# One hybrid encoder block on eight cores: four norms by square root and reciprocal, gate row copies split around the residual, channel-mixer convolution in 512-column operations

## The chip, the cores and the metric

The kernel runs on the 8 cores of one Trainium2 chip. Every core gets all weights and computes 64 of the 512 output rows (and two rows of halo ahead of them, so 66 rows of most tiles). The cores don't talk to each other. The metric is the device time of the slowest core, in microseconds (us).

Engine names in the views: PE is TensorE, DVE is VectorE, ACT is ScalarE, POOL is GpSimd, SP is the engine that only issues transfers here.

## The reference, cut to what matters

```python
def rms_norm(x, gain):
    y = xf * lax.rsqrt(jnp.mean(xf * xf, axis=-1, keepdims=True) + EPS)
    return y * gain
...
h = modulate(rms_norm(x, norm_mix_pre[l]), sh_m, sc_m)
y = hybrid_mixer(h, ...)                     # attention heads and delta-rule heads, projected by w_out
x = x + ga_m * rms_norm(y, norm_mix_post[l])

h = modulate(rms_norm(x, norm_ffn_pre[l]), sh_f, sc_f)
y = conv_ffn(h, ...)
x = x + ga_f * rms_norm(y, norm_ffn_post[l])
...
def conv_ffn(h, w_up, conv_w, conv_b, w_down):
    u = h @ w_up                             # 2048 x 11264
    u = causal_dwconv(u, conv_w, conv_b)     # width 3, one set of three taps and a bias per column
    gate, val = jnp.split(u, 2, axis=-1)
    return (silu(gate) * val) @ w_down       # 5632 x 2048
```

All tensors are float32. The outputs of the attention heads also pass an rms_norm per head.

## The kernel before, in words

**Weights.** Every product of weights is computed in two parts. A block of weights of 1 MB (128 x 2048) is a *load*; SP issues it. Each load is cut into two *parts* of 128 x 1024. For each part ACT writes `w_hi` (a copy rounded to fp32r, L1075), DVE writes `w_lo` (the source less `w_hi`, L1540), and PE multiplies with both. `w_hi` and `w_lo` hold four parts, so ACT may start part n when PE has used part n-4 (`w_used`). From the channel mixer on, 30 of the `w_lo` parts are made by POOL (L1528, `on_pool`). The loads land in a ring of 14 places (`raw_ffn`, `raw`, `raw_y`, `y`, `x_own`); SP waits at L545 and L557 until the place's earlier load has both its `w_lo` parts, and then issues the next load into it. Landing place and order are fixed ahead: one long list.

**Order of the work.** Each engine's order is written out by hand, with semaphores between engines. After the mixer come the output projection (`out_blocks`, 16 loads of `w_out`), the residual with the norm after the mixer, the norm ahead of the channel mixer, and the channel mixer itself. That one goes over 6 blocks of columns (`FBLK`: one of 512 columns, five of 1024). For each block: 4 or 8 loads of `w_up` for the gate half (`up(p, 0)`), as many for the value half (`up(p, 1)`), and one block later as many loads of `w_down` (`down(p)`); 132 loads in all. The result of an `up` stands in PSUM with tokens on partitions; ACT copies it out (`evac_u`, L1389), PE transposes it back into the same PSUM banks (`turn_u`, L572), and then columns are on partitions.

**The convolution** (`ffn_conv`, L2063 and L2065) runs on DVE over these banks: for each 128 columns and each of the three taps one operation of 128 x 64, 48 operations for a block of 1024 columns and 24 for the first block. They are a generator; a few of them run behind each `w_lo` part, as the long loop over `ffn_load` at the end of DVE's program says. `conv_g_ready` and `conv_v_ready` release the banks to the next `up` and the tiles to `silu_g` and `hidden`. The hidden block is split again (`hid_hi` on ACT, `hidden_lo` on DVE), and `down(p)` waits for it.

**The norms.** `rsqrt` computes the reciprocal root as exp(-0.5 ln(x)) on ACT: L1079 is Ln, L1080 is Exp, and each shows a table load (ACT_TABLE_LOAD) of its own ahead of it. It is used seven times, of which the last four are: the second group of attention heads (in ACT's `attend(1, ...)`, for L1927 on DVE), the norm after the mixer (`r1_ready`, for L2018), the norm ahead of the channel mixer (`xs_ready`; here ACT also scales the identity matrix into `rdiag`, L1375 and L1376, with which PE both transposes and scales x1 at L1002), and the last one (`r3_ready`, for L2143, after which the output is stored).

**The gate rows.** `gate_rows` on PE turns the per-column gates into rows: four banks of 66 x 512. Those of the mixer are copied to `gm_row` by ACT, those of the channel mixer to `gf_row` by DVE (`ffn_gate_row`, L2006): two ahead of the residual and two behind it. PE waits for all four before L1002 writes the same banks.

**The tail.** When the last part of `w_down` is used, ACT copies the four accumulators (L1435), PE folds their halves (L1062), ACT squares (L1438), DVE multiplies with the gate row (L2137) and sums (L2139), ACT makes the reciprocal root, DVE adds to the residual (L2143), and SP stores.

Of the kernel before, what the change touches and what calls it, by code (L numbers as in the profile page):

```python
# [21 lines left out]
P = 128  # L22
T = 512
# [201 lines left out]
def build(nc, I, consts, tmask, out):  # L225
# [5 lines left out]
    with ctx:  # L231
# [62 lines left out]
        diag = y2  # L294
        u_tok = [gm_row[:, 0:1024], gm_row[:, 1024:2048]]
        ffm.close()

        acc = [ctx.enter_context(nc.psum_tensor(f"acc{b}", [P, T], F32)) for b in range(2)]
        nb = ctx.enter_context(nc.psum_tensor("nb", [P, T], F32))
        G = [ctx.enter_context(nc.psum_tensor(f"G{b}", [P, T], F32)) for b in range(5)]  # L300
# [28 lines left out]
        def cs(c, n=P):  # L329
# [17 lines left out]
            wo_evac r1_ready x1_ready x1_ss x1_sum xs_ready h2_t h2_f h2_hi_done h2_ready  # L347
# [218 lines left out]
        def _(pe):  # L566
# [499 lines left out]
        def _(act):  # L1066
# [3 lines left out]
            def hi(part):  # L1070
# [4 lines left out]
                A(part_at(w_hi, part), src_of(part), ACT.Copy).then_inc(S["hi_ready"], 1)  # L1075

# [207 lines left out]
            def attend(g, between):  # L1284
# [20 lines left out]
                rsqrt(st[0:NT, 32:36], st[0:NT, 28:32], 1.0 / HD).then_inc(S["fox_ss_ready"], 1)  # L1305
# [61 lines left out]
            rsqrt(st[0:NT, 41:42], st[0:NT, 40:41], 1.0 / D).then_inc(S["r1_ready"], 1)  # L1367
# [73 lines left out]
            rsqrt(st[0:OWN, 41:42], st[0:OWN, 40:41], 1.0 / D).then_inc(S["r3_ready"], 1)  # L1441
# [90 lines left out]
        def _(v):  # L1532
# [360 lines left out]
            def attend(g, between, meanwhile, last):  # L1893
# [31 lines left out]
                v.wait_ge(S["fox_ss_ready"], g + 1)  # L1925
                yg = heads(y_fox[0:NT, g * 512:(g + 1) * 512])
# [117 lines left out]
            def ffn_conv(p, val):  # L2044
# [3 lines left out]
                dst = conv_t[val]  # L2048
                if p:
                    v.wait_ge(S["hid_f_ready"], p)  # L2050
                for half in range(n):
                    bank = up_bank(half, val)
                    v.wait_ge(S["u_turned"], up_count(p, val) + half + 1)
                    for r in range(FCONV):
                        if r:
                            v.wait_ge(S["fconv_step"], fconv_rounds)
                        for b in range(GRP):
                            col = V_FCONV + FB * val + GRP * (j0 + half) + b
                            wt = [vec[:, col + P * i:col + P * i + 1] for i in range(4)]
                            d = dst[:, (half * GRP + b) * OWN:(half * GRP + b + 1) * OWN]  # L2060
                            s_ = bank[:, b * NT + HALO - r:b * NT + NT - r]
                            if r == 0:
# [138 lines left out]
```

## Time and profile before

| what | value |
|---|---|
| runs | 1348.41, 1355.63, 1348.31 us; median 1348.41 us |
| the profiled execution | 1355.32 us, span 1353.3 us on core 3 (2.0 us lie around the span) |
| spans of the cores | 1346.6, 1342.5, 1340.9, 1353.3, 1340.3, 1348.5, 1351.7, 1343.5 us |
| DVE busy | 1041.5 us (77%), in the last 400 us nine tenths and more |
| PE busy | 1126.4 us (83%) |
| ACT busy | 681.7 us (50%) |
| POOL busy | 228.4 us (17%) |
| read from HBM by this core | 325.31 MB |

The page cuts the span into 40 slices of 33.8 us. The channel mixer takes slices 28 to 40. There DVE, PE and the DMA engines all stand at 8 or 9 tenths, so the shares alone don't tell which of them sets the pace. "Busy" of a DMA engine means that it has a packet under way, not that it moves data at its full rate; the GB/s row tells what was moved. Times below are us from the start of core 3's span.

### The profile page before, as it was taken

To read this page: it belongs to the slowest core of one execution; us is meant where nothing else is said; L and a number is where in the kernel's file an instruction comes from. 1 tells how busy PE (TensorE), PEld (TensorE's weight loads), DVE (VectorE), ACT (ScalarE), POOL (GpSimd) and SP (SyncE) were. 2 spreads that over 40 slices of the span, in tenths; PEclk is the share of its full clock that TensorE was granted. 3 is DMA by queue.
4 is the path that set the end of the run, shared out by engine and by line. 5 is a ranking of instruction groups with operands and counts; after the bars stand their busy time and mean duration, and the time that the engine had idled before them with its cause. 6 is when DMAs were issued, how large, how long until landed. Compare 5 with 4: busy or idle time off the path is not lost. (4 is left out here: it accounts for less than half of the span.)

```text
span 1353.3 us, 14621 instructions; the slowest of 8 cores (1340.3 to 1353.3 us)
## 1 busy us (share of the span) xinstructions
PE 1126.4 (83%) x5438; PEld 835.1 (62%) x5438; DVE 1041.5 (77%) x1323; ACT 681.7 (50%) x864; POOL 228.4 (17%) x154
## 2 busy tenths in 40 slices
PE   0476669798989898899888977997998989797976
PEld 0365557677867777787776765655555555554553
DVE  0578868867886866767847767587899999989896
ACT  2622226646445363422223113586776777676766
POOL 2011110021312213134211000000121222222210
PEclk9876779899999999999989888997998999999988
DMA  9898952736565554657567986899999999999991
GB/s 219 265 273 273 297 155 76 201 114 215 166 203 148 187 186 142 203 148 205 175 197 248 285 270 206 255 311 325 321 336 327 331 324 329 335 334 327 324 357 69
DMA packets 149254, 326.82 MB, mean 241 GB/s; under 512 B 6098, under 2 KB 61570, under 8 KB 142974
## 3 DMA queue, kind: packets, MB, share of 16 engines
q1 hardware_dynamic: 146560, 316.06, 72.9%
q0 software_dynamic: 2016, 5.60, 2.6%
q10 hardware_dynamic: 608, 4.23, 0.9%
q8 instruction: 43, 0.70, 0.2%
q14 instruction: 27, 0.22, 0.1%
HBM read 325.31 MB, written 0.56 MB: 241 GB/s over the span
## 5 line engine op out<-in xcount | busy, mean ns | idle before, releaser
L1075 ACT ACTIVATE w_hi<-raw 128x1024 fp32r<-128x1024 f32 x164 | 169.2, 1053 | 151.9 <-DMA raw<-w_in 125.7
L1540 DVE TENSOR_TENSOR w_lo<-raw,w_hi 128x1024 fp32r<-128x1024 f32 x160 | 205.7, 1300 | 40.7 <-ACT w_hi L1075 39.9
L1540 DVE TENSOR_TENSOR w_lo<-raw_ffn,w_hi 128x1024 fp32r<-128x1024 f32 x159 | 213.2, 1365 | 16.7 <-ACT w_hi L1075 15.7
L1075 ACT ACTIVATE w_hi<-raw_ffn 128x1024 fp32r<-128x1024 f32 x176 | 183.9, 1057 | 68.3 <-PE acc L1033 26.7
L591 PE MATMUL acc<-x_hi,w_hi 128*128 128x512 f32 x416 | 173.9, 418 | 10.3 <-DVE w_lo L1540 9.9
L593 PE MATMUL acc<-x_lo,w_hi 128*128 128x512 f32 x416 | 173.1, 416 | 0.0
L595 PE MATMUL acc<-x_hi,w_lo 128*128 128x512 f32 x416 | 170.7, 410 | 0.0
L1580 DVE SCALAR_TENSOR_TENSOR ada_one<-raw,cond,ada_one 128x1024 f32<-128x1024 f32 x97 | 130.1, 1342 | 25.4 <-DMA raw<-w_ada 22.6
L1049 PE MATMUL G<-w_hi,hid 128*128 128x512 f32 x176 | 81.3, 462 | 26.7 <-DVE w_lo L1540 23.0
L1500 POOL TENSOR_TENSOR work<-work,cst 128x512 f32<-128x512 f32 x48 | 74.2, 1553 | 165.3 <-PE G L621 108.4
L591 PEld LDWEIGHTS acc<-x_hi,w_hi 128*128 128x128 f32 x416 | 81.9, 197 | 29.1 <-issue 13.4
L595 PEld LDWEIGHTS acc<-x_hi,w_lo 128*128 128x128 f32 x416 | 81.5, 196 | 15.1
L593 PEld LDWEIGHTS acc<-x_lo,w_hi 128*128 128x128 f32 x416 | 81.9, 197 | 14.2 <-issue 0.5
L1528 POOL TENSOR_TENSOR w_lo<-raw_ffn,w_hi 128x1024 fp32r<-128x1024 f32 x17 | 43.4, 2555 | 241.3 <-ACT w_hi L1075 241.3
L1031 PE MATMUL acc<-w_hi,h_hi 128*66 128x512 f32 x176 | 71.6, 407 | 11.4 <-DVE w_lo L1540 8.7
L1050 PE MATMUL G<-w_lo,hid 128*128 128x512 f32 x176 | 76.1, 433 | 0.0
L1225 ACT ACTIVATE work<-G 128x512 f32<-128x512 f32 x40 | 23.8, 595 | 99.9 <-PE G L572 99.9
L621 PE MATMUL G<-work 128*128 128x128 f32 x432 | 58.0, 277 | 15.9 <-POOL work L1508 12.1
L1032 PE MATMUL acc<-w_lo,h_hi 128*66 128x512 f32 x176 | 70.5, 401 | 0.0
L1843 DVE TENSOR_TENSOR work<-work,G 128x256 f32<-128x256 f32 x40 | 16.8, 419 | 69.8 <-PE G L829 69.7
L1033 PE MATMUL acc<-w_hi,h_lo 128*66 128x512 f32 x176 | 70.3, 399 | 0.0
L1049 PEld LDWEIGHTS G<-w_hi,hid 128*128 128x128 f32 x176 | 36.5, 207 | 54.0 <-DVE w_lo L1540 39.3
(372 smaller groups left out, 2337.5 us busy)
## 6 DMA issues: line engine op xcount, KB each, us to landing
raw<-w_ada SPq DMA_DIRECT2D x62, 1024.0 KB, 6.1
raw_ffn<-w_up SPq DMA_DIRECT2D x52, 1024.0 KB, 22.0
raw<-w_in SPq DMA_DIRECT2D x49, 1024.0 KB, 6.9
raw_ffn<-w_down SPq DMA_DIRECT2D x26, 1024.0 KB, 24.1
raw<-w_up SPq DMA_DIRECT2D x20, 1024.0 KB, 21.8
kv<-w_ada SPq DMA_DIRECT2D x32, 512.0 KB, 11.0
raw<-w_ada SPq DMA_DIRECT2D x24, 512.0 KB, 11.2
raw_ffn<-w_out SPq DMA_DIRECT2D x10, 1024.0 KB, 17.6
```

The lines of the kernel that those rows point to most:

```text
L591: mm(acc[u % 2][:, :], hi[:, c], xs(x_hi, k), start=k == 0, stop=False)
L593: mm(acc[u % 2][:, :], hi[:, c], xs(x_lo, k), start=False, stop=False)
L595: last = mm(acc[u % 2][:, :], lo[:, c], xs(x_hi, k), start=False, stop=k == KB - 1)
L1031: mm(dst, xt(h2_hi, k), hi, start=k == 0, stop=False)
L1032: mm(dst, xt(h2_hi, k), lo, start=False, stop=False)
L1033: last = mm(dst, xt(h2_lo, k), hi, start=False, stop=k == KB - 1)
L1049: mm(G[q][:, :], lhs, part_at(w_hi, part)[:, c], start=p == 0 and kk == 0, stop=False)
L1050: last = mm(G[q][:, :], lhs, part_at(w_lo, part)[:, c], start=False, stop=p == NB - 1 and kk == 4 * n - 1)
L1075: A(part_at(w_hi, part), src_of(part), ACT.Copy).then_inc(S["hi_ready"], 1)
L1500: TT(heads(Upb[l % 2]), heads(Up_t), over_heads(cs(C_MU + P * (l + 1))), ALU.mult).then_inc(S["upb_ready"], 1)
L1540: TT(part_at(w_lo, part), src_of(part), part_at(w_hi, part).bitcast(F32), ALU.subtract)\
L1580: ins = STT(total, src, cond[:, k:k + 1], total, ALU.mult, ALU.add)
```

## The change

The reciprocal root of the last four norms is now a Sqrt on ACT and a reciprocal on DVE. A Sqrt whose result nobody reads stands ahead of the tail's copies. The scaling of the identity matrix goes from ACT to DVE. Of the four copies of gate rows into `gf_row`, ACT makes the first two, ahead of its squares; DVE makes the third between the residual and the sum of squares, and the fourth behind `rdiag`; PE waits for each bank by itself. The convolution of a block is now six operations over the whole block (128 x 512 in the blocks of 1024 columns, 128 x 256 in the first): three products of PSUM with taps that are broadcast over the 64 tokens, and three sums in SBUF (bias and the two shifted terms). For that the PSUM banks are declared in pairs, and the shifted terms go to the tile `h2`. The places in the loop where the operations run are thinned out to match. (The title says channel mixer: it is the convolution of `conv_ffn`.)

```diff
+        tap_t = [h2[:, 0:512], h2[:, 512:1024]]
...
+        acc01 = ctx.enter_context(nc.psum_tensor("acc", [P, 2 * T], F32))
+        nbG4 = ctx.enter_context(nc.psum_tensor("nbG", [P, 2 * T], F32))
...
-            pe.wait_ge(S["grow_ready"], 8)
             pe.wait_ge(S["xs_ready"], 1)
             for k in range(KB):
+                if k % 4 == 0:
+                    pe.wait_ge(*((S["gf_act"], k // 4 + 1) if k < 8 else (S["grow_ready"], k // 4 + 3)))
...
+            def root(dst, src, scale):
+                return A(dst, src, ACT.Sqrt, scale=scale, bias=eps[0:dst.shape[0]])
...
-                rsqrt(st[0:NT, 32:36], st[0:NT, 28:32], 1.0 / HD).then_inc(S["fox_ss_ready"], 1)
+                (root if g else rsqrt)(st[0:NT, 32:36], st[0:NT, 28:32], 1.0 / HD).then_inc(S["fox_ss_ready"], 1)
...
-            rsqrt(st[0:NT, 41:42], st[0:NT, 40:41], 1.0 / D).then_inc(S["r1_ready"], 1)
+            root(st[0:NT, 41:42], st[0:NT, 40:41], 1.0 / D).then_inc(S["r1_ready"], 1)
+            for k in range(2):
+                act.wait_ge(S["grow_done"], KB + 4 * k + 4)
+                A(gf_row[0:NT, k * 512:(k + 1) * 512], G[k][0:NT, :], ACT.Copy).then_inc(S["gf_act"], 1)
...
-            ch(rsqrt(st[0:NT, 43:44], st[0:NT, 42:43], 1.0 / D))
-            A(rdiag[0:NT, 0:HALO], ident[0:NT, OWN:NT], ACT.Copy, scale=st[0:NT, 43:44])
-            A(rdiag[0:NT, HALO:NT], ident[0:NT, 0:OWN], ACT.Copy, scale=st[0:NT, 43:44]).then_inc(S["xs_ready"], 1)
+            root(st[0:NT, 43:44], st[0:NT, 42:43], 1.0 / D).then_inc(S["r2_ready"], 1)
...
+            root(st[0:OWN, 46:47], st[0:OWN, 40:41], 1.0 / D)
             for q in range(4):
                 act.wait_ge(S["w_used"], 2 * N_W - 1 + q // 2)
                 A(y2[:, q * 512:(q + 1) * 512], G[q][:, :], ACT.Copy).then_inc(S["y2_evac"], 1)
...
-            rsqrt(st[0:OWN, 41:42], st[0:OWN, 40:41], 1.0 / D).then_inc(S["r3_ready"], 1)
+            root(st[0:OWN, 41:42], st[0:OWN, 40:41], 1.0 / D).then_inc(S["r3_ready"], 1)
...
-            ffn_gate_row(0)
-            ffn_gate_row(1)
             v.wait_ge(S["r1_ready"], 1)
+            ch(nc.vector.reciprocal(st[0:NT, 41:42], st[0:NT, 41:42]))
             v.wait_ge(S["own_in"], 48)
...
+            ffn_gate_row(2)
             v.wait_ge(S["x1_ss"], 4)
             nc.vector.reduce_sum(st[0:NT, 42:43], st[0:NT, 24:28], AX.X).then_inc(S["x1_sum"], 1)
-            ffn_gate_row(2)
+            v.wait_ge(S["r2_ready"], 1)
+            ch(nc.vector.reciprocal(st[0:NT, 43:44], st[0:NT, 43:44]))
+            TS(rdiag[0:NT, 0:HALO], ident[0:NT, OWN:NT], st[0:NT, 43:44], None, ALU.mult)
+            TS(rdiag[0:NT, HALO:NT], ident[0:NT, 0:OWN], st[0:NT, 43:44], None, ALU.mult).then_inc(S["xs_ready"], 1)
             ffn_gate_row(3)
...
-                            if r == 0:
-                                ins = TS(d, s_, wt[2], wt[3], ALU.mult, ALU.add)
-                            else:
-                                ins = STT(d, s_, wt[2 - r], d, ALU.mult, ALU.add)
...
+                TT(dst, u_at(0), taps_at(2), ALU.mult)
+                yield
+                TT(one_back, u_at(1), taps_at(1), ALU.mult)
+                yield
+                TT(two_back, u_at(2), taps_at(0), ALU.mult).then_inc(S["fconv_step"], 1)
+                yield
+                for term in (taps_at(3), one_back, two_back):
+                    fconv_rounds += 1
+                    v.wait_ge(S["fconv_step"], fconv_rounds)
+                    ins = TT(dst, dst, term, ALU.add)
+                    ins.then_inc(*((S["fconv_step"], 1) if term is not two_back else
+                                   (S["conv_v_ready" if val else "conv_g_ready"], 1)))
+                    yield
...
                         elif p + 1 == NB - 1 and 7 <= at < 13:
-                            run(v_conv[p + 1], 4)
+                            run(v_conv[p + 1], 1)
...
+            ch(nc.vector.reciprocal(st[0:OWN, 41:42], st[0:OWN, 41:42]))
```

## Rows read from the trace of the kernel before

**Rows 1.** Busy time by stretch: us, then PE, PEld, DVE, ACT, POOL, PEclk, DMA, GB/s.
```profile
850.00:857.00 7.00, 7.00 (x37) 5.85 (x36) 0.93 (x2) 0.00 (x0) 0.00 (x0) 1.00 0.28 99
1140.00:1190.00 50.00, 42.73 (x173) 26.25 (x172) 48.07 (x70) 35.79 (x37) 11.36 (x5) 0.97 1.00 330
1311.00:1322.00 11.00, 8.35 (x25) 4.86 (x24) 10.49 (x13) 7.30 (x9) 1.92 (x1) 0.84 0.99 408
1329.00:1340.00 11.00, 11.00 (x42) 6.96 (x41) 9.17 (x8) 8.52 (x11) 0.00 (x0) 1.00 0.00 0
```

**Rows 2.** Waits of SP (857 to 1300) and of ACT (945 to 1330).
```profile
SPq L557 <- DVE w_lo L1540: 154.7, 68, 7.4
ACT w_hi L1075 <- PE G L1050: 33.6, 35, 3.0
```

**Rows 3.** One load near the start: issue, median us from issue to landing, ACT's use.
```profile
933.94 6.96 SPq L557 DMA_DIRECT2D raw_ffn<-w_up  x2
raw_ffn<-w_up SPq DMA_DIRECT2D x2, 1024.0 KB, 25.1
978.65 1.05 ACT L1075 ACTIVATE w_hi<-raw_ffn 128x1024 fp32r<-128x1024 f32 x1
```

**Rows 4.** The same of the last load.
```profile
1296.91 2.54 SPq L557 DMA_DIRECT2D raw_ffn<-w_down  x1
raw_ffn<-w_down SPq DMA_DIRECT2D x2, 1024.0 KB, 31.9
1334.21 1.06 ACT L1075 ACTIVATE w_hi<-raw_ffn 128x1024 fp32r<-128x1024 f32 x1
```

**Rows 5.** DVE busy with L2065 and with L2063 in the channel mixer.
```profile
945.00:1320.00 375.00, 39.11 (x176) 0.96 1.00 331
...
945.00:1320.00 375.00, 25.65 (x88) 0.96 1.00 331
```

**Rows 6.** Durations min/median/max in ns of single DVE lines, whole span.
```profile
L1825 DVE TENSOR_TENSOR work<-G,sct x8: 677/679/684, 291.1 to 670.3; 128x512 f32<-128x512 f32 x8
L1843 DVE TENSOR_TENSOR work<-work,G x40: 408/421/424, 295.0 to 695.1; 128x256 f32<-128x256 f32 x40
L1822 DVE TENSOR_TENSOR work<-cst,work x8: 684/1524/1773, 289.6 to 669.7; 128x512 f32<-128x512 f32 x8
L1917 DVE RECIPROCAL st<-st x8: 147/148/150, 741.1 to 870.0; 66x1 f32<-66x1 f32 x8
```

**Rows 7.** Timeline about 1293, of DVE and of POOL.
```profile
1293.22 3.00 DVE L1540 TENSOR_TENSOR w_lo<-raw_ffn,w_hi 128x1024 fp32r<-128x1024 f32 x1
...
1292.75 2.39 POOL L1528 TENSOR_TENSOR w_lo<-raw_ffn,w_hi 128x1024 fp32r<-128x1024 f32 x1 [8.76 <-ACT w_hi L1075]
```

**Rows 8.** Timeline of the three norms ahead of the channel mixer.
```profile
880.60 0.69 DVE L1927 TENSOR_TENSOR work<-work,st 66x512 f32<-66x512 f32 x1 [2.89 <-ACT st L1080]
...
922.27 0.15 DVE L2010 TENSOR_REDUCE st<-st 66x1 f32<-66x4 f32 x1
924.76 2.73 DVE L2018 SCALAR_TENSOR_TENSOR x<-x,st,x_own 66x512 f32<-66x512 f32 x4 [0.44 <-ACT st L1080]
928.29 0.15 DVE L2020 TENSOR_REDUCE st<-st 66x1 f32<-66x4 f32 x1 [0.79 <-ACT gm_row L1371]
...
931.61 0.33 ACT L1376 ACTIVATE rdiag<-cst,st 66x64 f32<-66x64 f32 x1
```

**Rows 9.** Timeline of the tail.
```profile
1338.69 2.23 ACT L1435 ACTIVATE y<-G 128x512 f32<-128x512 f32 x4 [2.29 <-PE G L1050]
...
1339.73 3.65 PE L1062 MATMUL G<-y,cst 128*64 128x512 f32 x8
...
1344.12 1.28 ACT L1079 ACT_TABLE_LOAD   x1
1344.85 0.15 DVE L2139 TENSOR_REDUCE st<-st 64x1 f32<-64x4 f32 x1
1347.25 2.73 DVE L2143 SCALAR_TENSOR_TENSOR x<-y,st,x 64x512 f32<-64x512 f32 x4 [2.26 <-ACT st L1080]
```

More of the change, by code:

```diff
@@ L294, in build @@
         diag = y2
+        tap_t = [h2[:, 0:512], h2[:, 512:1024]]
         u_tok = [gm_row[:, 0:1024], gm_row[:, 1024:2048]]
         ffm.close()
-        acc = [ctx.enter_context(nc.psum_tensor(f"acc{b}", [P, T], F32)) for b in range(2)]
-        nb = ctx.enter_context(nc.psum_tensor("nb", [P, T], F32))
-        G = [ctx.enter_context(nc.psum_tensor(f"G{b}", [P, T], F32)) for b in range(5)]
+        acc01 = ctx.enter_context(nc.psum_tensor("acc", [P, 2 * T], F32))
+        nbG4 = ctx.enter_context(nc.psum_tensor("nbG", [P, 2 * T], F32))
+        acc = [acc01[:, b * T:(b + 1) * T] for b in range(2)]
+        nb = nbG4[:, 0:T]
+        G = [ctx.enter_context(nc.psum_tensor(f"G{b}", [P, T], F32)) for b in range(4)] + [nbG4[:, T:2 * T]]
         def w(k, n=1):
@@ L1925, in attend @@
                 v.wait_ge(S["fox_ss_ready"], g + 1)
+                if g:
+                    ch(nc.vector.reciprocal(st[0:NT, 32:36], st[0:NT, 32:36]))
                 yg = heads(y_fox[0:NT, g * 512:(g + 1) * 512])
@@ L2047, in ffn_conv, with taps_at @@
                 j0, n = FBLK[p]
-                dst = conv_t[val]
+                v.wait_ge(S["u_turned"], up_count(p, val) + n)
+                bank = (nbG4 if val else acc01)[:, 0:n * T].rearrange("p (s c) -> p s c", s=n)[:, :, 0:GRP * NT]
+                bank = bank.rearrange("p s (b t) -> p s b t", b=GRP)
+                def taps_at(i):
+                    col = V_FCONV + P * i + FB * val + GRP * j0
+                    cols = vec[:, col:col + GRP * n].rearrange("p (s b) -> p s b", s=n)
+                    return cols.unsqueeze(3).to_broadcast([P, n, GRP, OWN])
@@ L2049, in ffn_conv, with u_at @@
+                def u_at(r):
+                    return bank[:, :, :, HALO - r:NT - r]
+                dst, one_back, two_back = (t[:, 0:n * GRP * OWN].rearrange("p (s b t) -> p s b t", s=n, b=GRP)
+                                           for t in (conv_t[val], tap_t[0], tap_t[1]))
                 if p:
                     v.wait_ge(S["hid_f_ready"], p)
[L2051 to L2061, printed above, removed]
-                            if r == 0:
-                                ins = TS(d, s_, wt[2], wt[3], ALU.mult, ALU.add)
-                            else:
-                                ins = STT(d, s_, wt[2 - r], d, ALU.mult, ALU.add)
-                            if b < GRP - 1:
-                                pass
-                            elif r < FCONV - 1:
-                                ins.then_inc(S["fconv_step"], 1)
-                                fconv_rounds += 1
-                            elif half == n - 1:
-                                ins.then_inc(S["conv_v_ready" if val else "conv_g_ready"], 1)
-                            yield
@@ L2107, in _ @@
                     elif kind == "gate" and p == 2:
-                        if at < 8:
-                            run(v_conv[1], 3)
-                    elif kind == "gate" and p > 2 and at < 4:
-                        run(v_conv[p - 1], 2)
+                        if at < 6:
+                            run(v_conv[1], 1)
+                    elif kind == "gate" and p > 2 and at in (0, 2):
+                        run(v_conv[p - 1], 1)
                     if kind == "gate" and p >= 2:
@@ L2118, in _ @@
                         hidden_lo(0)
-                    if kind == "val" and p and at >= 8:
-                        run(g_conv[p], 2)
+                    if kind == "val" and p and at >= 8 and at % 2 == 0:
+                        run(g_conv[p], 1)
                     if kind == "down" and p + 1 < NB:
-                        if at < 4:
-                            run(g_conv[p + 1], 2)
+                        if at in (0, 2):
+                            run(g_conv[p + 1], 1)
                         elif p + 1 == NB - 1 and 7 <= at < 13:
-                            run(v_conv[p + 1], 4)
-                        elif p and p + 1 < NB - 1 and at >= 8:
-                            run(v_conv[p + 1], 2)
+                            run(v_conv[p + 1], 1)
+                        elif p and p + 1 < NB - 1 and at >= 8 and at % 2 == 0:
+                            run(v_conv[p + 1], 1)
                     if kind == "down" and p == NB - 2:
```

8 lines of the change are left out of this document (4 added, 4 removed).

## The prediction, made blind

> **What bounds the kernel now.** The page's busy shares don't decide it: in the channel mixer DVE, PE and the DMA engines are all near full. I read the busy times by stretch first [rows 1]. From 857 us on (0.28 before, 1.00 after) the DMA share stands at 1.00, and about 330 GB/s come in, until the last load has landed; behind 1329 it is 0.00. So the loads are one unbroken stream. Beside it DVE is busy 48.1 of 50 us: DVE is what paces the computing.
>
> Which of the two sets the end? For that I followed single loads. Near the start two loads go out at 934, land 25.1 us later (959.0), and ACT takes the first at 978.7 [rows 3]: it lies landed for 19.6 us. The last one goes out at 1296.9, lands 31.9 us later (1328.8), and ACT takes it at 1334.2 [rows 4]: 5.4 us. This is load 14 and load 131 of 132. The stream brings one each (1328.8 - 959.0) / 116 = 3.19 us (the median of two loads at either end, hence 116), the engines use one each (1334.2 - 978.7) / 117 = 3.04 us. The computing starts late and catches up, and when the loads are all used it is still 5.4 us behind the stream. Until then ACT waits for no transfer at all (its waits in the stretch are for PE), and SP waits for DVE to free places [rows 2], which costs nothing as long as other loads are under way: at 25 to 32 us of flight and 3.19 us per load it is 8 to 10 of them.
>
> So the kernel has two bounds 5.4 us apart. **A faster DVE gains 5.4 us and no more**; then the stream sets the end. Only what comes behind the last landing gains beyond that.
>
> **The parts of the change.**
>
> *Convolution.* It goes from 88 + 176 operations, 25.65 + 39.11 = 64.8 us [rows 5], to 60 of 128 x 512 and 12 of 128 x 256. The nearest rows are a product of PSUM with values broadcast over the free dimension, 0.68 us (L1825), and a 256-column one with a PSUM operand, 0.42 us (L1843) [rows 6]: 60 x 0.68 + 12 x 0.42 = 45.8 us. No row reads two PSUM banks in one operation; the bounds are the shortest (60 x 0.677 + 12 x 0.408 = 45.5) and the 1.773 us that a 512-column operation took at most (L1822, 256 columns at half of it: 117). I take 45.8, since the product's row has the same operands in kind. DVE saves 19.0 us. Order and waits: the first product now waits for both transposed halves, the operations run behind parts 8, 10, 12, 14 and 0, 2, so the conv_ready signals come one part earlier or at the same place; who waits behind them is `up` of the next block on PE, SiLU on ACT and `hidden`.
>
> *The norms and gate rows ahead of the channel mixer* [rows 8]. Second attention group: DVE waits 2.9 us for a chain of two table loads (1.28 each, the length in rows 9), Ln and Exp; with one load less and a reciprocal of 0.15 us [rows 6] more, 1.2 us. Norm after the mixer: sum done at 922.42, L2018 at 924.76. Sqrt is loaded already, so 0.29 for Sqrt and 0.15 for the reciprocal; the product between ends at about 923.0, L2018 starts at 923.3: 1.5 us. The two gate row copies that filled DVE's wait go to ACT, which idles there until the first x1; ready 0.6 us each before the square; at nothing. If that cover is gone, they cost 1.2 us. Norm ahead of the mixer: sum done at 928.44, `rdiag` at 931.94, 3.5 us; now Sqrt 0.29, reciprocal 0.15, two small products of 0.2 to 0.3 and hand-overs, 1.2 us: 2.3 us. The third gate row lies in DVE's wait for the squares, the fourth in its wait for PE's first bank. Sum 5.0 us of earlier start, of which the end sees nothing: computing was late against the stream there by 19.6 us and goes to 14.6.
>
> *Together* the computing would be 19.0 + 5.0 = 24.0 us earlier at the last load, and the stream allows 5.4. It catches up by (19.6 - 5.4) / 117 + 19.0 / 132 = 0.27 us per load, so it meets the stream some 55 loads behind load 14, at about 1140 us; from there on ACT waits for transfers. PE keeps that pace: it is busy 42.7 of 50 us at a load per 3.04 us [rows 1], 2.6 us per load, with 3.19 there.
>
> *The tail* [rows 9]. From ACT's start on the last load to its first copy are 1338.69 - 1334.21 = 4.5 us, since DVE stands behind by then; and of it ACT is idle 2.3. Without a backlog: two parts on ACT 2.1 us, then the unread Sqrt with its load, 1.28 + 0.29: 3.7 us, and PE is through its first part by then. Gain 0.8. The last norm: sum done at 1345.00, L2143 at 1347.25. Now Sqrt 0.29, reciprocal 0.15, hand-overs 0.15: 1345.6, gain 1.65 us. If the cover of the unread Sqrt failed, 1.3 of it would be lost.
>
> **Sum**: 5.4 + 0.8 + 1.65 = 7.85. I take off 0.85, because the last block's hidden tile (value half convolved in parts 7 to 12 of the `down` before it) can't be ready before its loads have come, and then the last loads start with a few us of lag, made up at roughly 0.7 us each. Gain 7.0: the profiled execution's 1355.3 would be 1348.3. It lies 6.9 above the median of the runs, 1348.41; on that the forecast is **1341.4 us**, 0.5% less.
>
> The trace shows nothing between the table load (to 1345.40) and what follows. The Trainium skill, page "ScalarE: Activation LUTs", section "What ACT_TABLE_LOAD costs", adds a drain of 1.38 us to each 1.28 us of load. By that the unread Sqrt would overrun its cover by about 1.2 us and the gain would be 5.8 us in place of 7.0.
>
> **Rivals.**
>
> *A late tail on the last block (12%).* The lag above isn't made up, 2 to 5 us of landed waiting remain, gain 3 to 4: about 1345. For it: in 1311 to 1322, over exactly that hand-over, PE is busy only 8.35 of 11 us. Against: a load takes DVE 2 x 1.2 us and arrives each 3.19.
>
> *TensorE at 1.2 GHz in the tail (13%).* In 1329 to 1340 PE was fully busy and had 2.4 GHz (PEclk 1.00); in 1311 to 1322, at 8.35 of 11, it had 0.84 of it, so parts at 1.2 GHz [rows 1]. When loads come at the stream's pace, PE does 4 matmuls of about 0.26 us (11.0 / 42) per 1.6 us part, two thirds busy. If the clock is low then, the fold takes 7.3 instead of 3.65 us [rows 9] and the last parts 0.8 more: 1341.4 + 4.5 = 1345.9.
>
> *Slower: POOL holds the sums (5%).* L1822, two SBUF operands beside a busy POOL, takes 1.52 at the median and 1.77 us at most against 0.68 to 0.69 alone [rows 6]; a `w_lo` met by POOL's takes 3.00 [rows 7] instead of 1.2. The old convolution has one SBUF tensor per operation, the new one has 36 sums with two. At +1.09 us each that is 39 us: DVE loses 20 instead of gaining 19, the last load is taken 20 - 5 = 15 us later than now, and with the norm's 1.65 it ends at 1348.4 + 13.4 = 1361.8. It decides from 24 us on, 0.67 us per sum. POOL is busy 11.4 of 50 us, so a fourth or fifth of the sums will be met, some 8 us. Beside it: the Trainium skill, page "SBUF — State Buffer", section "SBUF: two separate sides", says that a DVE operation with two SBUF inputs and a GpSimd operation that reads SBUF exclude each other for a whole instruction; by that rule, the rows agree. The same end would come from products at double length.
>
> *The stream gives way (6%).* 408 GB/s in 1311 to 1322 against 330 before, at the same DMA share [rows 1]: the rate isn't the engines' own limit, and it rises when another load on the memory is gone (core 2 ends 12 us earlier). If it rises with earlier requests too, all of 24.0 + 0.8 + 1.65 counts: 1348.4 - 26.5 = 1321.9. Against: 8 to 10 loads are always waiting already. Beside it: the Trainium skill, page "HBM Reference", section "Specifications (TRN2)", gives about 358 GB/s to each core of a pair that streams; at that rate the stream would be some 8% shorter.
>
> *The change doesn't do what it says (2%)*: the tail's Sqrt still finds a load in front of it; 1342.7.
>
> **Numbers.** 62% is left for the forecast (1339 to 1344, the gain between 4.4 and 9.4). The range leaves out the two far cases (11%) and takes in the others and the spread of runs: 1337 to 1347.5. About 1% is what a measurement of this kernel can tell. Faster than 1334.9: the stream giving way and a little spread, 7%. Slower than 1361.9: half of POOL's case and worse bounds, 4%. Within: 89%.
>
> **What would show it.** DVE's convolution at 46 us in 72 operations. Waits of ACT for DMA from about 1140 on (none now). GB/s per stretch unchanged at 330, the last load taken less than 1 us after landing, `rdiag` 5 us earlier, one table load in the copies' cover and none at L2143. Wrong would be: the stretch 1140 to 1290 above 340 GB/s, ACT never waiting for a transfer, or sums over 1 us at the median.

## The result, and the profile after

The changed kernel takes 1346.03 us, the median of 22 runs, against 1351.88 us for the kernel before in 22 runs beside it. The ratio is 0.9956, 95% interval 0.994 to 0.9972: 0.44% less, some 5.9 us. Here and below the medians in us are of all runs, and the ratios leave out those that fell into a slower state of the chip (4 of the changed kernel's 22 here), so a ratio isn't quite that of the two medians. The change is within 1%, and the number lies near the forecast (7.0 us less, 0.5%). The way to it was not the forecast one. The biggest term of the sum, 5.4 us from the convolution, came out at less than one; a term that had been counted as nothing brought 4.5.

The head of the page after. Its execution took 1348.98 us in all:

```profile
span 1347.2 us, 14424 instructions; the slowest of 8 cores (1329.8 to 1347.2 us)
...
PE 1129.7 (84%) x5438; PEld 838.7 (62%) x5438; DVE 1030.0 (76%) x1135; ACT 672.8 (50%) x855; POOL 248.8 (18%) x154
```

The slowest core is number 3 again; its span was 1353.3 us before.

**The convolution is cheaper, as forecast.** Busy time of DVE with the three products (L2080, L2082, L2084) and with the sums (L2089), in the stretch of [rows 5]; the first two products have the same row. Columns: stretch, its length, DVE busy (instructions), PEclk, DMA share, GB/s.

```profile
945.00:1320.00 375.00, 7.67 (x12) 0.95 0.99 333
...
945.00:1320.00 375.00, 7.62 (x12) 0.95 0.99 333
...
945.00:1320.00 375.00, 26.09 (x36) 0.95 0.99 333
```

7.67 + 7.67 + 7.62 + 26.09 = 49.05 us in 72 operations, against 64.76 in 264. DVE has 15.7 us less to do there; the forecast said 19.0. The products are as forecast (22.96 us; 30 x 0.68 + 6 x 0.42 = 22.9), the sums took 3.2 us more.

**It bought nothing at the last load.** Two stretches by engine, the first the one of [rows 1]; the columns are those of [rows 1]:

```profile
1140.00:1190.00 50.00, 42.68 (x172) 25.86 (x171) 46.48 (x40) 35.56 (x37) 15.78 (x4) 0.97 0.99 332
1240.00:1290.00 50.00, 47.65 (x203) 27.99 (x204) 43.53 (x38) 36.44 (x38) 13.50 (x5) 0.97 1.00 335
```

DVE falls from 48.07 to 46.48 of 50 us, and PE does what it did before (42.73, now 42.68). POOL rises from 11.36 to 15.78 us and executes four operations where it executed five. DMA share and rate are as before. On this core ACT waits for no transfer in the whole channel mixer, although the forecast let it do so from 1140 us on; the last load lies landed for 10.8 us before ACT takes it. Of the other cores only core 4 waits for transfers at all, 1.4 us in sum, close to the end.

**Where the time went** is in PE's waits for `w_lo` (945 to 1300 us; us in all, how many, the longest). Before:

```profile
PE G L1049 <- DVE w_lo L1540: 16.2, 22, 2.1
...
PE acc L1031 <- DVE w_lo L1540: 8.7, 7, 1.8
...
PE G L1049 <- POOL w_lo L1528: 3.1, 3, 1.0
...
PE acc L1031 <- POOL w_lo L1528: 0.9, 2, 0.5
```

After:

```profile
PE G L1053 <- POOL w_lo L1537: 16.9, 8, 2.8
...
PE acc L1035 <- POOL w_lo L1537: 7.5, 6, 2.1
...
PE G L1053 <- DVE w_lo L1549: 4.4, 11, 0.5
...
PE acc L1035 <- DVE w_lo L1549: 0.5, 2, 0.3
```

Before, the sum is 28.9 us, 24.9 of it for DVE's parts. After, it is 29.3 us, 24.4 of it for POOL's. PE is stalled as long as before; the one who keeps it waiting has changed. Core 3 isn't special in this: over loads 2 to 131, PE's waits for `w_lo` are 37.6 us before in the mean of the eight cores, 1.7 of it for POOL's parts, and 37.5 after, 24.9 of it for POOL's. POOL makes about one in nine of the `w_lo` parts, and PE takes the parts in order, so a late part of POOL stops it just as a late part of DVE does. PE waits for 15 of POOL's 30 parts on this core, for 6 before. The durations of POOL's parts (ns, shortest/median/longest), before and after:

```profile
L1528 POOL TENSOR_TENSOR w_lo<-raw_ffn,w_hi x17: 2377/2416/3211, 964.4 to 1305.5; 128x1024 fp32r<-128x1024 f32 x17
```

```profile
L1537 POOL TENSOR_TENSOR w_lo<-raw_ffn,w_hi x17: 2371/2417/5462, 957.0 to 1301.9; 128x1024 fp32r<-128x1024 f32 x17
...
L1537 POOL TENSOR_TENSOR w_lo<-raw_y,w_hi x4: 2408/3702/5466, 1006.1 to 1266.1; 128x1024 fp32r<-128x1024 f32 x4
```

The longest goes from 3.21 to 5.47 us. Over all eight cores (240 parts) the mean is 2.53 us before and 3.24 after. One of the long ones, on the timeline of DVE and POOL:

```profile
1238.07 0.68 DVE L2089 TENSOR_TENSOR conv<-conv,h 128x512 f32<-128x512 f32 x1
1238.67 2.35 DVE L1549 TENSOR_TENSOR w_lo<-raw_ffn,w_hi 128x1024 fp32r<-128x1024 f32 x2
1240.94 0.68 DVE L2089 TENSOR_TENSOR conv<-conv,h 128x512 f32<-128x512 f32 x1
1241.55 5.63 DVE L1549 TENSOR_TENSOR w_lo<-raw_ffn,w_hi 128x1024 fp32r<-128x1024 f32 x3
...
1239.50 5.46 POOL L1537 TENSOR_TENSOR w_lo<-raw_ffn,w_hi 128x1024 fp32r<-128x1024 f32 x1 [8.18 <-ACT w_hi L1079]
```

POOL's part begins at 1239.50. DVE goes on at full pace: two parts in 2.35 us, a sum in 0.68. Only in the next three parts is a delay, 5.63 where three take 3.5; those 2.1 us are about what a POOL part of 2.4 would cost DVE if it was let in behind the first of the three. So POOL was the one that waited, by this reading for some 3 us. The sums and the parts of `w_lo` all have two operands in SBUF; the old convolution had one of its operands in PSUM, and POOL got in there. That reading is tested below.

**The norms did what was forecast.** Timeline after, the rows that answer to [rows 8]:

```profile
877.36 0.17 DVE L1936 RECIPROCAL st<-st 66x4 f32<-66x4 f32 x1 [1.36 <-ACT st L1083]
...
919.14 0.15 DVE L2021 TENSOR_REDUCE st<-st 66x1 f32<-66x4 f32 x1
...
919.92 0.16 DVE L2024 RECIPROCAL st<-st 66x1 f32<-66x1 f32 x1
...
920.11 2.73 DVE L2028 SCALAR_TENSOR_TENSOR x<-x,st,x_own 66x512 f32<-66x512 f32 x4
...
923.63 0.15 DVE L2031 TENSOR_REDUCE st<-st 66x1 f32<-66x4 f32 x1 [0.19 <-ACT gm_row L1382]
...
924.34 0.22 DVE L2034 TENSOR_SCALAR rdiag<-cst,st 66x2 f32<-66x2 f32 x1
924.48 0.25 DVE L2035 TENSOR_SCALAR rdiag<-cst,st 66x64 f32<-66x64 f32 x1
```

The wait in the second attention group falls from 2.89 to 1.36 us, less 0.2 for the reciprocal: 1.3 us. Sum to L2028 falls from 2.34 to 0.82 us (1.5). Sum to the end of `rdiag` falls from 3.50 to 0.95 us (2.5). Together 5.3 us, against 5.0 forecast. And the tail, the rows that answer to [rows 9]:

```profile
1331.97 1.28 ACT L1083 ACT_TABLE_LOAD   x1
...
1333.26 0.30 ACT L1083 ACTIVATE st<-st,cst 64x1 f32<-64x1 f32 x1
...
1334.24 2.22 ACT L1444 ACTIVATE y<-G 128x512 f32<-128x512 f32 x4 [0.68 <-PE G L1054]
...
1340.38 0.15 DVE L2158 TENSOR_REDUCE st<-st 64x1 f32<-64x4 f32 x1
...
1340.89 0.15 DVE L2160 RECIPROCAL st<-st 64x1 f32<-64x1 f32 x1 [0.36 <-ACT st L1083]
...
1341.08 2.73 DVE L2163 SCALAR_TENSOR_TENSOR x<-y,st,x 64x512 f32<-64x512 f32 x4
```

From the sum's end to L2163 it is 1341.08 - 1340.53 = 0.55 us, where it was 2.25: 1.7 us gained (forecast 1.65). The load of the table lies in the cover of the last parts; ACT still waits 0.68 us for PE behind it.

**The sum, by stages.** One execution has one slowest core, and cores start the channel mixer some 20 us apart, so I averaged each stage over the eight cores of a trace. Stages: from the landing of the channel mixer's first load to ACT's start on load 2; from there to load 131; from there to the first `y2` copy; from there to the end.

| kernel | to load 2 | 2 to 131 | to the first copy | to the end | sum | last load lies landed | last landing to the end |
|---|---|---|---|---|---|---|---|
| before | 33.1 | 391.4 | 4.5 | 14.6 | 443.6 | 6.2 | 25.3 |
| after | 28.6 | 390.6 | 4.5 | 12.9 | 436.6 | 5.5 | 22.9 |

The differences are 4.5, 0.8, 0.0 and 1.7 us; their sum, 7.0, lies in the interval of the times, 3.8 to 8.1 us. With next to no waiting for transfers in either kernel, an earlier start goes through to the end in full. The mean of 5.5 us after hides a wide spread, though: the last load lies landed for 0.3 us on core 4 and for 10.8 on core 3 (4.9 to 7.1 before), so the change ends close to the point at which the stream takes over.

### The profile page after: what moved, and what is told of

It reads as the page before. It is cut to its first block and busy times, and to the rows that moved or that the text cites. A ratio compares the mean times of both kernels' runs of the same rounds, so it can differ in the third digit from the quotient of the medians.

```text
span 1347.2 us, 14424 instructions; the slowest of 8 cores (1329.8 to 1347.2 us)
## 1 busy us (share of the span) xinstructions
PE 1129.7 (84%) x5438; PEld 838.7 (62%) x5438; DVE 1030.0 (76%) x1135; ACT 672.8 (50%) x855; POOL 248.8 (18%) x154
## 5 line engine op out<-in xcount | busy, mean ns | idle before, releaser
L1549 DVE TENSOR_TENSOR w_lo<-raw,w_hi 128x1024 fp32r<-128x1024 f32 x160 | 209.0, 1320 | 42.3 <-ACT w_hi L1079 41.5
L1053 PE MATMUL G<-w_hi,hid 128*128 128x512 f32 x176 | 82.4, 468 | 28.6 <-POOL w_lo L1537 16.9
L1537 POOL TENSOR_TENSOR w_lo<-raw_ffn,w_hi 128x1024 fp32r<-128x1024 f32 x17 | 54.2, 3189 | 226.1 <-ACT w_hi L1079 226.1
L596 PEld LDWEIGHTS acc<-x_lo,w_hi 128*128 128x128 f32 x416 | 82.8, 199 | 14.4 <-issue 0.5
L1852 DVE TENSOR_TENSOR work<-work,nbG 128x256 f32<-128x256 f32 x40 | 16.8, 420 | 71.0 <-PE nbG L832 70.9
## 6 DMA issues: line engine op xcount, KB each, us to landing
raw<-w_ada SPq DMA_DIRECT2D x24, 512.0 KB, 10.8
```

What stands on the lines that cost most here:

```text
L596: mm(acc[u % 2][:, :], hi[:, c], xs(x_lo, k), start=False, stop=False)
L1053: mm(G[q][:, :], lhs, part_at(w_hi, part)[:, c], start=p == 0 and kk == 0, stop=False)
L1549: TT(part_at(w_lo, part), src_of(part), part_at(w_hi, part).bitcast(F32), ALU.subtract)\
```

## The experiments

The theory at this point: **DVE's operations with two SBUF operands keep POOL out, POOL's late parts stop PE, and that eats the convolution's 15.7 us.** Rivals: PE itself is too slow (it was busy 47.65 of 50 us); the convolution is slower in its new form than its rows say; the transfers end the loop after all, only not visibly.

### One part of the change at a time

`e1_norms_only` has the norms and gate rows with the old convolution; `e2_conv_only` has the new convolution with the old norms.

```diff
# e1: the convolution of the kernel before
-                TT(dst, u_at(0), taps_at(2), ALU.mult)
...
+                                ins = TS(d, s_, wt[2], wt[3], ALU.mult, ALU.add)
...
# e2: the norms of the kernel before, four times
-            root(st[0:OWN, 41:42], st[0:OWN, 40:41], 1.0 / D).then_inc(S["r3_ready"], 1)
+            rsqrt(st[0:OWN, 41:42], st[0:OWN, 40:41], 1.0 / D).then_inc(S["r3_ready"], 1)
```

Expected of the norms alone:

> The four norms and the gate row copies of the change, with the convolution of before. Theory (POOL): the norms bring all of it, the earlier start of the channel mixer by 4.5 us (mean of the cores, first w_hi part of block 0 against the first landing, 33.1 before and 28.6 after) and 1.7 us in the tail; the convolution brings nothing, because POOL's w_lo parts take 3.24 instead of 2.53 us and PE waits for them. Ratio to before 0.9955, POOL's parts stay at 2.5 us. Rival (stream): the end is bound by the stream of loads, so that either half alone brings nearly all of it: 0.995. Rival (PE): the same as the theory here.

Expected of the convolution alone:

> The convolution of the change, with the norms and gate rows of before. Theory (POOL): ratio 0.999 to 1.001 though DVE's convolution falls from 65 to 46 us; POOL's w_lo parts at 3.1 us or more, and PE waits for them some 20 us. Rival (stream): 5.4 us of the 5.4 that the stream allows, ratio 0.9955 to 0.996. Rival (PE paces, POOL's waits don't matter): 1.000, with the waits of ACT for PE as before.

Measured: the norms alone 0.998 (0.9947 to 1.0014), the convolution alone 1.0032 (0.9984 to 1.0079). Neither is told from no change by its time; the theory's 0.9955 for the norms is in the interval, but so is 1. The time of the convolution alone does speak against the rival by which the stream ends the loop, which asked for 0.9955 to 0.996. The stages say more:

| kernel | to load 2 | 2 to 131 | to the first copy | to the end | sum | last load lies landed | mean POOL part |
|---|---|---|---|---|---|---|---|
| norms only | 28.7 | 390.7 | 4.5 | 12.9 | 436.8 | 6.2 | 2.53 |
| convolution only | 34.5 | 393.8 | 4.5 | 14.6 | 447.4 | 14.4 | 3.26 |

By the stages the norms have 6.8 of the 7.0 us. The convolution alone doesn't shorten the loop, it takes 2.4 us more over 129 loads. POOL's parts are long with the new convolution alone (3.26) and short with the norms alone (2.53), so their length belongs to the convolution. PE's waits with the convolution alone are those of the whole change:

```profile
PE G L1052 <- POOL w_lo L1535: 16.8, 8, 2.8
...
PE acc L1034 <- POOL w_lo L1535: 7.5, 6, 2.1
...
PE G L1052 <- DVE w_lo L1547: 4.3, 11, 0.5
```

### The same kernel without POOL's parts

```diff
         def on_pool(part):
-            return 2 * W_FFN + 16 <= part < 2 * N_W - 8 and part % 2 == 1 and ffn_load(part // 2)[2] % 4 == 1
+            return False
```

DVE now makes all parts, some 30 more of them; this is `e3_after_no_pool`.

> The changed kernel with every w_lo part of the channel mixer on DVE, none on POOL. DVE gets 30 parts of 1.22 us (36.6 us) more, and no part of it is held any more (mean of a part 1.36 to 1.22 us, some 30 us less). Theory (POOL): PE's 21 us of waiting for POOL go, the kernel gets faster than the change: ratio to before 0.990 to 0.995. Rival (stream): the end stays at 0.9955. Rival (PE): 0.9955 too. If DVE's 36.6 us decide: slower, 1.00 or more.

Measured: 0.9897 (0.9838 to 0.9956), 1336.63 against 1354.22 us; the theory asked for 0.990 to 0.995, and the 0.9955 of two rivals lies just inside the interval, so the trace has to decide. Stages: 28.6, 385.0, 3.7, 12.9, sum 430.2. The loop is 5.6 us shorter than in the whole change, and now it meets the stream: ACT waits for transfers (945 to 1300 us),

```profile
ACT w_hi L1079 <- DMA raw_ffn<-w_up: 19.7, 20, 1.5
```

the last load is taken at once on every core, and from the last landing to the end it takes 16.5 us on nearly all. It meets it at loads 57 to 71, depending on the core, where the forecast had about 69. Loads 2 to 60, which hardly any transfer holds up, take 164.4 us here and 176.2 in the whole change: 0.20 us per load. So PE isn't what is too slow, nor is the convolution. What DVE did with `w_lo`, in the rows of the whole change and of this kernel (945 to 1290 us; PE, PEld, DVE and, where it works, POOL):

```profile
945.00:1290.00 345.00, 183.14 (x451) 71.36 (x452) 269.90 (x198) 88.91 (x28) 0.96 1.00 333
```

```profile
945.00:1290.00 345.00, 181.99 (x462) 69.94 (x462) 274.02 (x230) 1.00 0.99 334
```

198 parts in 269.90 us are 1.36 each, 230 in 274.02 are 1.19 each. The 32 parts more cost DVE 4 us. POOL's help was worth next to nothing to DVE: each of its parts cost DVE's parts about as much time as one of them takes.

### POOL's parts let in again: sums that read PSUM

To see that it is the sums that keep POOL out, and not their number or place, `e4_sums_from_psum` lets them read one operand in PSUM, with everything else as in the change, POOL's parts included. What it computes isn't the convolution.

```diff
-                    ins = TT(dst, dst, term, ALU.add)
+                    ins = TT(dst, u_at(0), term, ALU.add)
```

> The changed kernel, but the three sums of each convolution read PSUM in place of their first SBUF operand, so that what they compute isn't the convolution; same number, size and place. They then have one SBUF operand. Theory (POOL held by DVE operations with two SBUF operands, the sums among them): POOL's w_lo parts fall from 3.24 towards 2.6 us, PE waits less for them, ratio to before 0.990 to 0.994. Rival (it is the w_lo parts of DVE standing closer together that hold POOL, not the sums): POOL's parts stay above 3.1 us and the time at 0.9955.

Measured: 0.9915 (0.9873 to 0.9956), inside the 0.990 to 0.994 expected by the theory; the rival's 0.9955 is at the very edge of the interval, and its "above 3.1 us" is not met. The mean POOL part falls from 3.24 to 2.71 us, and the longest is near what it was before the change:

```profile
L1537 POOL TENSOR_TENSOR w_lo<-raw_ffn,w_hi x17: 2389/2508/3203, 972.0 to 1308.2; 128x1024 fp32r<-128x1024 f32 x17
```

The stages are 29.0, 384.9, 3.6, 12.9, sum 430.4; the loop meets the stream at loads 74 to 97. Same count, same place and nearly the same time of the sums; only where they read is different. One could object that a DVE that waits for transfers lets POOL in by itself. But up to load 60, where no core has met the stream, the mean part is already 2.77 us, against 3.17 in the change and 2.56 before, and PE waits for POOL's parts for 3.7 us in place of 9.9. So most of what makes POOL's parts late is the second SBUF operand of the sums, and with POOL let in again the change meets the stream, though later than forecast.

### The kernel before without POOL's parts, and the norms without them

If POOL's parts were never worth anything, the kernel before should gain too when they go.

> The kernel before with every w_lo part on DVE. Theory (POOL's parts hold DVE's for about as long as DVE would need to make them): DVE gets 30 x 1.22 = 36.6 us more and loses some 30 to 40 us of being held, so ratio 0.997 to 1.004. Rival (POOL is a loss in itself, whatever the convolution): 0.993 or less, as the change without POOL is 0.6% faster than the change with it.

> Norms and gate rows of the change, convolution of before, no w_lo part on POOL: what the new convolution is worth once POOL is out of the way. Theory: DVE has 19 us more work than in the change without POOL and paces again, near 3.0 us per load against 2.83; ACT meets the stream late or not at all: ratio 0.993 to 0.997. Rival (the convolution brings nothing even then; leaving POOL out does it all): 0.990, as the change without POOL.

Both have `on_pool` returning False and the old convolution; the second has the new norms. Measured: 0.9993 (0.9955 to 1.0032) and 0.9974 (0.9934 to 1.0014). The traces speak more clearly than these times: stages 33.3, 385.1, 3.6, 14.6 (sum 436.6) and 27.9, 390.0, 3.6, 12.9 (sum 434.4). In both the last load is taken at once on every core and the loop is bound by transfers. The norms start the computing 5.4 us earlier and the loop then takes 4.9 more: with the stream as the bound an earlier start gives nothing back at the end but the tail's 1.7 us, just as the prediction's model has it.

The first time is where its theory put it (0.997 to 1.004), the second just above its range (0.993 to 0.997), but the traces go against both theories. Without POOL's parts the loop of the old convolution takes 385.1 us in place of 391.4 and meets the stream (at loads 82 to 94, with the new norms at 67 to 77): so by the stages POOL's parts are a loss in the kernel before too, and DVE does not pace the old convolution's loop to its end, as the second theory had it.

Loads 2 to 60 take 170.3 and 170.2 us with the old convolution, 164.4 with the new (above): 5.9 us in 58 loads, 0.10 per load. That is the convolution's work where nothing takes it back, and 15.7 us over 132 loads are 0.12.

### Is it the stream that sets the end then?

`e7_no_pool_less_stream` is the change without POOL's parts, and its loads from 14 on move three quarters of their columns only; the computing is the same in amount, its result is not.

```diff
+                if wn >= W_FFN + 14:
+                    c = slice(0, 3 * src.shape[2] // 4)
+                    place, src = place[:, :, c], src[:, :, c]
                 sp.dma_start(place, src).then_inc(landed(wn)[0], 16)
```

> The change without POOL, and from the channel mixer's load 14 on each load brings three quarters of its columns (the rest of the place keeps what lay there, so that the result isn't the reference's); all computing stays. Theory (without POOL the stream sets the end from about load 60 on, at 3.16 us per load): the loads come at about 2.4 us, ACT waits for none, the engines go on at the 2.83 us per load that they have up to load 60, the last load is used 18 to 22 us earlier: ratio 0.974 to 0.978. Rival (engines at their own limit there too): 0.990.

Measured: 0.9751 (0.9701 to 0.9802), in the 0.974 to 0.978 expected. Loads 2 to 131 take 358.5 us in place of 385.0, 26.5 us less where 18 to 22 were expected; ACT waits for no transfer, and PE and DVE set the pace:

```profile
945.00:1240.00 295.00, 284.61 (x1232) 169.92 (x1231) 284.33 (x283) 233.62 (x241) 0.00 (x0) 1.00 0.94 296
```

PE and DVE are both busy 284 of 295 us. 358.5 / 129 = 2.78 us is what the computing needs per load; the stream's 3.16 to 3.19 is above it, and the loop with POOL's parts (390.6 / 129 = 3.03) lies between. So fewer bytes go straight into time once POOL's parts are out. With the full loads the stream doesn't give way: its pace was the same in every kernel measured in one set, whether its requests came early or late.

### Half of POOL's parts

```diff
-            return ... and ffn_load(part // 2)[2] % 4 == 1
+            return ... and ffn_load(part // 2)[2] % 8 == 1
```

> The change with 16 of the 30 parts of w_lo left on POOL (one in 16 parts, not one in 8). Theory: half of PE's waits for POOL go; computing about halfway between the change and the one without POOL, which is enough to meet the stream before the end in most cores: ratio 0.990 to 0.993. Rival (what helped without POOL was something else than the number of its parts): 0.9955.

Measured: 0.9971 (0.994 to 1.0002), outside the 0.990 to 0.993 expected; by its time alone the rival's 0.9955 would fit better. The trace does what was expected: stages 27.4, 391.0, 3.7, 12.9 (sum 435.0), last load taken at once, 16.5 us behind the last landing, stream met at loads 63 to 76, mean POOL part 2.89 us, PE's waits for POOL 12.3 us in the mean of the cores against 24.9 in the change. What misses is the time, and it misses by as much as those of the two kernels without POOL's parts above, which ran beside it.

### The same again, side by side

For that reason the change, the change without POOL's parts, and the kernel before without them ran once more, beside each other.

> The changed kernel itself, on the same chip as the next two. Theory: the computing never or hardly meets the stream, so it keeps the norms' earlier start (4.5 us) and tail (1.7 us): ratio 0.9956 as measured first.

> The change without parts on POOL, beside the change itself. Theory (the end is the last landing plus a tail that nothing hides): from the last landing to the end 16.5 us in every core, against 24.6 to 26 in the kernel before, so 8 to 9.5 us less, ratio 0.993 to 0.994; the earlier start of the channel mixer counts for nothing here; 2 to 3 us faster than the change. Rival (its first ratio of 0.990 holds): 6 us or more faster than the change.

> The kernel before without parts on POOL, beside the two. Theory (as for the one above): last landing to end 18.3 us, 6 to 7.5 less than before, ratio 0.9945 to 0.9955. Rival (leaving POOL out is worth nothing in the kernel before, as its first ratio of 0.9993 says): 0.999.

| kernel | median us | ratio to before (95%) | stages | sum | last landing to the end |
|---|---|---|---|---|---|
| the change | 1352.05 | 0.9929 (0.9903 to 0.9954) | 27.8, 393.5, 4.2, 12.9 | 438.4 | 19.5 |
| the change, no POOL parts | 1347.65 | 0.9892 (0.9859 to 0.9925) | 28.1, 389.8, 3.7, 12.9 | 434.5 | 16.5 |
| before, no POOL parts | 1345.96 | 0.9893 (0.9854 to 0.9932) | 33.8, 384.9, 3.6, 14.6 | 436.9 | 18.3 |

The kernel before took 1364.49 us beside these three.

None of the three ratios is the expected one. The change has 0.9929, and 0.9956 lies just outside its interval; here ACT waits for transfers on four of the eight cores, from load 95 on at the earliest, so the same kernel now met the stream on some cores, and its mean POOL part was 2.98 us. The change without POOL's parts has 0.9892 against 0.993 to 0.994, and the kernel before without them 0.9893 against 0.9945 to 0.9955; the latter's interval excludes its rival's 0.999. What came as expected is the way from the last landing to the end, 16.5 and 18.3 us. The change without POOL's parts is 4.4 us faster than the change, which lies between the 2 to 3 of the theory and the 6 or more of its rival. Loads 2 to 60 take 176.8, 168.8 and 173.0 us, so the new convolution is worth 4.2 us there (0.07 per load), and leaving out POOL's parts 8.0 (0.14).

Waits of ACT for transfers in the second of them (945 to 1320 us), and its last loads:

```profile
ACT w_hi L1079 <- DMA raw_ffn<-w_up: 21.0, 18, 2.3
...
ACT w_hi L1079 <- DMA raw_ffn<-w_down: 11.6, 14, 1.4
```

```profile
1320.54 2.01 ACT L1079 ACTIVATE w_hi<-raw_ffn 128x1024 fp32r<-128x1024 f32 x2 [0.49 <-DMA raw_ffn<-w_down]
1323.03 2.01 ACT L1079 ACTIVATE w_hi<-raw_ffn 128x1024 fp32r<-128x1024 f32 x2 [0.48 <-DMA raw_ffn<-w_down]
1325.05 1.28 ACT L1083 ACT_TABLE_LOAD   x1
```

ACT starts on each load as it lands, half a us idle before it, and goes on to the table load without a break. That is what the prediction had said of the whole change.

How far times and stages go together, by set of kernels measured beside each other. (The second set ran on another chip than the first and the third. The stage sums of a kernel that meets the stream hold the stream's pace too, which was 3.16 us per load in the first set and in the trace of after, and 3.19 in the second, the third and the trace of before; over 131 loads that is 4 us.) The difference to the kernel before beside it, from the ratio, against the difference of the stage sums to the 443.6 of the kernel before (us):

| set | kernels: by the times / by the stages |
|---|---|
| the result | change -5.9 / -7.0 |
| first | norms only -2.7 / -6.8; convolution only +4.3 / +3.8; no POOL -13.9 / -13.4; sums from PSUM -11.5 / -13.2 |
| second | before, no POOL -0.9 / -7.0; norms, no POOL -3.5 / -9.2; less stream -33.7 / -39.9; half of POOL -3.9 / -8.6 |
| third | change -9.7 / -5.2; change, no POOL -14.7 / -9.1; before, no POOL -14.6 / -6.7 |

Within a set the kernels stand to each other as their stages say, to 2 us or so in the second and to 5 or less elsewhere. Against the kernel before a whole set is off by up to 8 us, in the second all one way and in the third all the other. What the kernel before did differently there isn't settled: cores begin the channel mixer anywhere from 886 to 925 us, and where the slowest core falls in that is in every median; and no trace of the kernel before was taken beside any of the three sets. So what leaving out POOL's parts is worth to the kernel before stays open between 0.1% and 1.1%; that the change without POOL's parts beats the change with them is what the medians say (0.9897 against 0.9956, and 0.9892 against 0.9929 side by side, 4.4 us apart) and the stages too (6.4 and 3.9 us), but the intervals of the ratios overlap.

## Why the prediction was right or wrong, point by point

**Two bounds 5.4 us apart: right for the kernel before, and no use for the change.** The stream is fixed (330 GB/s before, 332 to 335 after, and its pace the same in all kernels of a set), and computing that is fast enough meets it. It did so in all five traces with the new norms and full loads whose POOL parts were gone, halved or not held up: there 16.5 us lie between the last landing and the end on almost every core, where 24.6 did on core 3 before. The forecast's full sum of 7.85 makes that 16.75. The 2.6 us per load for PE was a little low but cost nothing: with less stream PE is busy 284.61 of 295 us at 2.78 per load, 2.7, still below the stream's 3.16.

**"A faster DVE gains 5.4 us": the step that failed.** DVE's convolution did become cheaper (15.7 us; 19.0 forecast; the missing 3.2 us are in the sums, of which one took 2.17 us). The loop got 0.8 us. The prediction took DVE as the one that paces the computing and gave its saved time to the loop. But DVE's pace counts only through the `w_lo` parts that PE waits for, and one in nine of these is POOL's. PE's waits for DVE's parts fell from 35.9 to 12.6 us (mean of the cores), and its waits for POOL's, which took up to 5.47 us, rose from 1.7 to 24.9. One of the prediction's own signs of being wrong, "ACT never waiting for a transfer", came true on seven of the eight cores.

**Where the clue was.** The rival "POOL holds the sums" had it in hand: [rows 6] show a two-SBUF operation of DVE at 1.52 us beside POOL against 0.68, and [rows 7] a part held to 3.00. The mechanism was the right one and its direction was the wrong one. It priced only what DVE loses to POOL (39 us at worst, then 8), never what POOL loses to DVE, and it didn't ask who waits for POOL. DVE lost 3.2 us on core 3 by the meetings of the sums, and between 1.7 and 3.9 on the others; POOL lost 0.71 us per part in the mean, and PE waited for half of its parts. The Trainium skill, page "SBUF — State Buffer", section "SBUF: two separate sides", has the rule by which a DVE operation with two SBUF inputs and a GpSimd operation that reads SBUF exclude each other for a whole instruction, whichever starts first: the exclusion works both ways, and the trace agrees, with 2.4 against 5.46 us for the same POOL operation. The rival's time, 1361.8, did not come.

**"The end sees nothing of the earlier start": wrong.** It was right in size (5.3 us by the rows, 4.5 by the stages, 5.0 forecast) and wrong in its effect, because it hung on the step above. Since computing hardly met the stream in that trace (1.4 us of waiting, on one core of eight), by the stages all of it arrived at the end. It is the largest part of the gain. Where computing does meet the stream, it is worth nothing, as the norms without POOL's parts show: 5.4 us earlier at load 2, 4.9 us given back until load 131. In the third set the change and the kernel before, both without POOL's parts, have the same ratio, 0.9892 and 0.9893, but their intervals (0.0033 and more to either side) would hide 4 us.

**The tail.** The last norm brought 1.7 us (1.65 forecast). The 0.8 us that ACT should make up ahead of its first copy were not there in the change (4.5 as before), because the backlog was still there; without POOL's parts it was 3.6 to 3.7, the forecast 3.7. The 0.85 us taken off for the last block's hand-over did not show in those kernels: every core took its last load at once.

**The table's load.** Beside the forecast stood the drain of 1.38 us per load that the Trainium skill gives, page "ScalarE: Activation LUTs", section "What ACT_TABLE_LOAD costs". Here the load ends at 1333.25 and the Sqrt behind it starts at 1333.26, so none shows between these two, and none ahead of the load, which starts at 1331.97, when the last `w_hi` part is done. ACT then still waits 0.68 us for PE at L1444.

**The rivals.** TensorE at 1.2 GHz in the tail did not occur: the time from first copy to the end is 12.9 us in every kernel with the new norm, early or late, and in the change without POOL's parts, whose last loads come at the stream's pace, the granted clock of 1300 to 1328 us is 1.00. A late tail on the last block did not either. The stream did not give way.

In all: the number came near by luck, because two errors went against each other. The convolution and ACT's catching up brought 0.8 us in place of 5.4 + 0.8 - 0.85, and the earlier start, counted at nothing, brought 4.5.

## What to carry to other kernels

Before work is taken off an engine, ask which other engine's results its consumer waits for in the same order, and what the new form of the work does to that engine. If DVE and GpSimd share an element-wise job, look whether DVE operations with both operands in SBUF, back to back, hold GpSimd up, as they did here; keep one operand in PSUM, or don't share: here the shared parts freed DVE of next to nothing. And a stage gained ahead of a loop counts in full as long as the loop isn't bound by transfers, and not at all once it is; so find out which before you price it.

## What the runs showed of the hardware that was not expected

- A GpSimd subtraction of 128 x 1024 that takes 2.4 us at the median took 5.46 beside DVE operations with two SBUF operands, while DVE ran several of these ahead of it (1239.50 to 1244.96). The delay isn't shared evenly.
- Parts made by POOL instead of DVE left DVE as busy with `w_lo` as if it made them all: over loads 2 to 118 the durations of DVE's parts add up to 285.8 us in the change (204 parts) and to 282.5 without POOL's parts (232), mean of the cores.
- Products of 512 columns that read two PSUM banks in one operation, with one operand broadcast, took 0.684 us, one with a single bank 0.679 [rows 6].
- The pace of the stream was 3.16 us per load in one set of kernels and 3.19 in two others, one of them on the first set's chip, and within a set the same for all kernels with full loads.
